# Eight input-projection tiles beside attention: half of the contraction as seven block products on sums

## What was changed

Tiles 4 to 11 are taken as four pairs. The first half of the contraction (blocks 0 to 3) of a pair is a two by two block matrix product: rows are the two tiles, the inner index is blocks 0 and 1 against blocks 2 and 3, and columns are the first and the second 516 tokens. It is done by seven block products, on four sums of weight blocks (`s_sum`, GpSimd) and four sums of input blocks (`t_raw_x`, made once from halves of x that are loaded again, scaled and summed before attention). Each sum is split into high and low again. The second half of the contraction is done plainly, into the same banks. A stage (one chunk of attention) takes a quarter of the tokens from each half, 258 columns, for both tiles: 7 block products of 6 matmuls and 4 plain ones of 12, that is 90 matmuls of 258 columns, where it took 72 of 344. Three banks serve four outputs; ScalarE copies one bank onto another (the seed), VectorE copies three partial results (`kept_done`) and adds them back, and GpSimd scales one tile of the pair by the row scale after. The convolution and some smaller VectorE work lie in other stages than before, and the gate tables are loaded later.

```diff
+N_GEMM = N_TILES - (ATT1 - ATT0)
+HALF, SUB = TT // 2, TT // 4
+BLOCKS = 8
...
+        T3, T2, T1, T4 = range(4)
+        t_raw_x = [by_k(t) for t in (mixT[:, 0, :], t_sums[:, TT:2 * TT], zT[:, 9, :], zT[:, 10, :])]
+        t_high_x = [by_k(t) for t in (mixT_r[:, 1, :], t_sums_r[:, 0:TT], x_r[:, 0:TT], x_r[:, TT:2 * TT])]
+        t_low_x = [by_k(t) for t in (mixT_r[:, 0, :], t_sums_r[:, TT:2 * TT], z_r[:, TT:2 * TT], z_r[:, 2 * TT:3 * TT])]
+        x_11 = by_k(x_ring[:, 0, :])
...
+        a11, a12, a21, a22 = quarters(w_stage[:, 0, :])
+        hq, lq, lqf = quarters(w_hi[:, 0, :]), quarters(w_lo[:, 0, :]), quarters(w_lo_f[:, 0, :])
+        more = quarters(t_sums_r[:, 2 * TT:2 * TT + 1024])
+        W1, W7, W6, W2, W5, W4, W3 = range(7)
+        s_high = hq + [more[0], more[1], z_r[:, 512:768]]
+        s_low = lq + [more[2], more[3], z_r[:, 768:1024]]
+        s_from = [a11, lqf[1], lqf[2], a12, a21, a22, a11]
+        Z_OF = {4: 2, 5: 3, 6: 4, 7: 5, 8: 6, 9: 7, 10: 2, 11: 3}
...
+            return ((0, 2, 1), (1, 0, 2), (2, 1, 0))[s % 3]
...
+            load_x_half(x_ring[:, 0, :], 0, 0)
+            load_x_half(t_sums[:, TT:2 * TT], 2, 1)
+            load_blocks(0)
+            sp.wait_ge(memsq_done, MT)
+            load_x_half(zT[:, 9, :], 0, 1)
+            sp.wait_ge(rstdp_done, NG)
+            load_x_half(zT[:, 10, :], 2, 0)
+            load_plain(0)
...
+            def block(bank, n, x, first):
+                hi, lo = s_high[n], s_low[n]
+                for k in range(2):
+                    wk = slice(k * P, (k + 1) * P)
+                    for part, (w, xx) in enumerate(((hi, x[0]), (hi, x[1]), (lo, x[0]))):
+                        last = pe.matmul(ps[:, bank, 0:SUB], w[:, wk], xx[:, k, :], start=(first and k == 0 and part == 0),
+                                         stop=(k == 1 and part == 2), skip_group_check=True)
+                return last
+            def plain(bank, v, cols):
+                for k in range(4):
+                    wk = slice(v * 512 + k * P, v * 512 + (k + 1) * P)
+                    for part, (w, xx) in enumerate(((w_hi, x_hi), (w_hi, x_lo), (w_lo, x_hi))):
+                        last = pe.matmul(ps[:, bank, 0:SUB], w[:, 1, wk], xx[:, 4 + k, cols], start=False,
+                                         stop=(k == 3 and part == 2), skip_group_check=True)
+                return last
...
+            def stage(s):
+                p, u = s // 2, s % 2
+                a, b, sub = at_a(s), at_b(s), slice(u * SUB, (u + 1) * SUB)
+                bx, by, bz = banks(s)
+                xa, xb = ((x_hi[:, k:k + 2, cols], x_lo[:, k:k + 2, cols]) for k, cols in ((0, a), (2, b)))
+                xc = (x_hi[:, 2:4, a], x_lo[:, 2:4, a])
+                def sums(t):
+                    return t_high_x[t][:, :, sub], t_low_x[t][:, :, sub]
+                if u == 0:
+                    scores(s)
+                pe.wait_ge(slow_done, 7 * p + 1)
+                if s == 0:
+                    pe.wait_ge(z_used, 3 * ATT0 - 2)
+                else:
+                    pe.wait_ge(ev_done, 4 * s - 2)
+                block(bx, W1, xa, True).then_inc(pr_done, 1)
+                if u == 1:
+                    scores(s)
+                pe.wait_ge(slow_done, 7 * p + 2)
+                if s == 0:
+                    pe.wait_ge(z_used, 3 * ATT0 - 1)
+                    pe.wait_ge(xlo_done, KT - XG + 1)
+                else:
+                    pe.wait_ge(ev_done, 4 * s)
+                block(bz, W7, sums(T3), True).then_inc(pr_done, 1)
+                pe.wait_ge(slow_done, 7 * p + 3)
+                pe.wait_ge(seed_done, s + 1)
+                if s == 0:
+                    pe.wait_ge(xlo_done, KT - XG + 2)
+                block(by, W6, sums(T2), False).then_inc(pr_done, 1)
+                pe.wait_ge(slow_done, 7 * p + 4)
+                block(bx, W2, xc, False)
+                pe.wait_ge(plow_done, 2 * p + 1)
+                plain(bx, 0, a).then_inc(pr_done, 1)
+                pe.wait_ge(slow_done, 7 * p + 5)
+                if s == 0:
+                    pe.wait_ge(xlo_done, KT - XG + 3)
+                pe.wait_ge(kept_done, 3 * s + 2)
+                block(by, W5, sums(T1), False).then_inc(pr_done, 1)
+                pe.wait_ge(slow_done, 7 * p + 6)
+                if s == 0:
+                    pe.wait_ge(xlo_done, KT - XG + 4)
+                block(bz, W4, sums(T4), False)
+                pe.wait_ge(plow_done, 2 * p + 2)
+                plain(bz, 1, a).then_inc(pr_done, 1)
+                pe.wait_ge(slow_done, 7 * p + 7)
+                pe.wait_ge(kept_done, 3 * s + 3)
+                block(bx, W3, xb, False)
+                for t in range(2):
+                    pe.wait_ge(pn_done, s * 4 + (2 + 2 * t))
+                    if s == 5 and t == 0:
+                        pe.wait_ge(sp_exp, 1)
+                    for n in range(4):
+                        last = pe.transpose(ps[:, 5 + t, n * P:(n + 1) * P],
+                                            probs[:, (4 * t + n) * P:(4 * t + n + 1) * P], ident[:, :])
+                    last.then_inc(pTp_done, 1)
+                plain(bx, 0, b).then_inc(pr_done, 1)
+                plain(by, 1, b).then_inc(pr_done, 1)
+                if u == 1:
+                    pe.wait_ge(pT_done, p * 4 + 4)
+                    if p > 0:
+                        pe.wait_ge(c_done, p)
+                    values()
...
+            def s_highs(p, forms):
+                act.wait_ge(w_in[0], 32 * (p + 2))
+                for n in forms:
+                    if n in (W7, W6, W5, W3):
+                        act.wait_ge(ssum_done, 4 * p + {W7: 1, W6: 2, W5: 3, W3: 4}[n])
+                    if p == 0:
+                        act.wait_ge(z_done, 9)
+                    else:
+                        act.wait_ge(pr_done, (2 * p - 1) * BLOCKS + {W1: 1, W7: 2, W6: 3, W2: 4, W5: 5, W4: 6, W3: 7}[n])
+                    act.activation(s_high[n], s_from[n], ACT.Copy).then_inc(shigh_done, 1)
...
+            s_highs(0, (W1,))
+            act.wait_ge(t_in, 64)
+            scale_x(t_raw_x[T2], 2)
+            scale_x(t_raw_x[T1], 0)
+            scale_x(x_11, 0)
+            scale_x(t_raw_x[T4], 2)
...
+            s_highs(0, (W5, W4, W3))
+            for t in (T3, T2, T1):
+                t_highs_x(t)
+            plain_highs(0)
...
+            def attention(s):
+                p, u = s // 2, s % 2
+                bx, by, bz = banks(s)
+                act.wait_ge(pr_done, BLOCKS * s + 1)
+                if s == 0:
+                    act.wait_ge(z_used, 3 * ATT0)
+                else:
+                    act.wait_ge(ev_done, 4 * s - 1)
+                act.activation(ps[:, by, 0:SUB], ps[:, bx, 0:SUB], ACT.Copy).then_inc(seed_done, 1)
+                if s == 0:
+                    t_highs_x(T4)
...
+                if u == 1 and p < 3:
+                    s_highs(p + 1, (W1, W7, W6, W2, W5, W4))
...
+            def s_sum(p, n):
+                to, x, y, op = ((lqf[1], a11, a21, ALU.subtract), (lqf[2], a22, lqf[1], ALU.subtract),
+                                (a21, a21, a22, ALU.add), (a11, a12, lqf[2], ALU.subtract))[n]
+                if n == 0:
+                    pool.wait_ge(w_in[0], 32 * (p + 2))
+                if n < 2:
+                    if p == 0:
+                        pool.wait_ge(z_done, 9)
+                    else:
+                        pool.wait_ge(pr_done, (2 * p - 1) * BLOCKS + 2 + n)
+                if n in (1, 3):
+                    pool.wait_ge(ssum_done, 4 * p + n)
+                pool.tensor_tensor(to, x, y, op).then_inc(ssum_done, 1)
+            def s_lows(p, forms):
+                for n in forms:
+                    pool.wait_ge(shigh_done, 7 * p + n + 1)
+                    pool.tensor_tensor(s_low[n], s_from[n], s_high[n].bitcast(F), ALU.subtract).then_inc(slow_done, 1)
...
+            def early_blocks(p):
+                s_sum(p, 0)
+                s_sum(p, 1)
+                s_lows(p, (W1,))
+                s_sum(p, 2)
+                s_sum(p, 3)
+                s_lows(p, (W7, W6, W2, W5, W4))
+            def by_rstd(s):
+                z = ab(zT[:, Z_OF[ATT0 + s // 2 * 2 + 1], :], s)
+                pool.wait_ge(ev_done, 4 * s + 4)
+                pool.tensor_tensor(z, z, ab(rstdB[:, :], s), ALU.mult).then_inc(rm_done, 1)
+            early_blocks(0)
+            s_lows(0, (W3,))
+            pool.wait_ge(tsum_done, 3)
+            pool.wait_ge(tscale_done, 8)
+            pool.tensor_tensor(t_raw_x[T4], t_raw_x[T4], t_raw_x[T2], ALU.subtract).then_inc(tscale_done, 1)
+            plain_lows(0)
...
+            evac(3, 0, mixT[:, 7, grp(0)])
+            dve.wait_ge(kvp_done, 1)
+            dve.wait_ge(tscale_done, 4)
+            dve.tensor_tensor(t_raw_x[T3], t_raw_x[T2], t_raw_x[T1], ALU.subtract).then_inc(tsum_done, 1)
+            dve.wait_ge(tscale_done, 6)
```

(139 more changed lines are left out.)

245 lines of the change are left out of this document (153 added, 92 removed).

## The program it belongs to

```
h = rmsnorm(x, g_pre)                       # 1024 prompt tokens and 8 sample tokens, 1024 wide
z = h @ w_in                                # 19 column tiles of 128: q, gc, xb, v, ga, gb, u
u, v, ga, xb, gb, q, gc = split(z)
k_mem, v_mem = rmsnorm(mem) @ w_mk, rmsnorm(mem) @ w_mv
out_c = softmax(q k_mem^T / 8) v_mem * silu(gc)          # 4 heads of 64, 256 memory tokens
out_b = rg_lru(causal_conv(xb)) * silu(gb)
out_a = u * (tril(w_s) vnorm(v) + b_s) * silu(ga)
y = x + rmsnorm(concat(out_a, out_b, out_c) @ w_out, g_post)
```

## Where the time went without the edit

| | |
|---|---|
| median of the runs | 375.35 us |
| the profiled execution | 375.22 us, span 373.5 us |
| granted TensorE clock, mean | 0.999 of full speed |
| busy in the span: TensorE, VectorE, ScalarE, GpSimd | 98%, 72%, 55%, 31% |
| attention with tiles 4 to 11 | about 64 to 180 us |
| there, 110 to 130 us of the span | TensorE 20.00 us busy, VectorE 15.00, ScalarE 7.78, GpSimd 5.22 |
| there, 190 to 210 us (tile 12 onward) | TensorE 20.00 us busy, VectorE 14.69 |
| 210 to 230 us | TensorE 20.00 us busy, VectorE 19.87 |

### Profiler output for the unedited kernel

How to read it: one execution, slowest core, us unless ns; L and a number is a source line. 1 busy time by engine, 2 the same in 40 slices (tenths; PEclk the granted TensorE clock), 3 DMA queues, 4 the chain that set the end, 5 groups by cost and what they waited for, 6 DMA issues and landing times. The chain is left out here.

```text
span 373.5 us, 5659 instructions
## 1 busy us (share of the span) xinstructions
PE 366.1 (98%) x2262; PEld 341.5 (91%) x2262; DVE 269.9 (72%) x354; ACT 204.2 (55%) x354; POOL 115.9 (31%) x62
## 2 busy tenths in 40 slices
PE   7999999999999999999999999999999999999994
PEld 7999889998999999899899998999998889988883
DVE  4998893422347656438646999688389999869986
ACT  6986823752452452456659923964749218470522
POOL 1031770361341220624185053502451673000000
PEclk9999999999999999999999999999999999999999
DMA  8995034521120142413310102612305014030353
GB/s 280 398 408 232 0 115 115 189 93 57 58 91 23 56 120 78 152 57 106 122 58 0 58 0 59 240 44 112 114 1 170 2 56 146 25 118 0 109 199 146
DMA packets 18938, 41.13 MB, mean 110 GB/s; under 512 B 4408, under 2 KB 8800, under 8 KB 18656
## 3 DMA queue, kind: packets, MB, share of 16 engines
q1 hardware_dynamic: 18768, 40.70, 31.4%
q10 hardware_dynamic: 144, 0.08, 0.1%
HBM read 35.90 MB, written 4.87 MB: 109 GB/s over the span
## 5 line engine op out<-in xcount | busy, mean ns | idle before, releaser
L486 PE MATMUL ps<-x_hi,w_hi 128*128 128x344 f32 x450 | 146.4, 325 | 0.0
L486 PE MATMUL ps<-x_hi,w_lo 128*128 128x344 f32 x450 | 143.8, 320 | 0.0
L486 PE MATMUL ps<-x_lo,w_hi 128*128 128x344 f32 x450 | 143.7, 319 | 0.0
L486 PEld LDWEIGHTS ps<-x_hi,w_hi 128*128 128x128 f32 x450 | 84.6, 188 | 3.2 <-issue 3.0
L1228 POOL TENSOR_TENSOR w_lo<-w_stage,w_hi 128x1024 fp32r<-128x1024 f32 x17 | 43.1, 2538 | 135.4 <-ACT w_hi L850 121.0
L486 PEld LDWEIGHTS ps<-x_lo,w_hi 128*128 128x128 f32 x450 | 84.6, 188 | 0.2
L486 PEld LDWEIGHTS ps<-x_hi,w_lo 128*128 128x128 f32 x450 | 84.6, 188 | 0.0
L1352 DVE TENSOR_TENSOR zT<-ps,rstdB 128x344 f32<-128x344 f32 x33 | 16.8, 513 | 34.7 <-PE ps L486 34.6
L850 ACT ACTIVATE w_hi<-w_stage 128x1024 fp32r<-128x1024 f32 x17 | 17.8, 1054 | 21.1 <-PE ps L486 21.1
L926 ACT ACTIVATE probs<-ps,negm 128x256 f32<-128x256 f32 x32 | 14.9, 472 | 11.2 <-DVE negm L1469 10.9
L939 ACT ACTIVATE probsT<-ps 128x512 f32<-128x512 f32 x8 | 4.8, 600 | 25.3 <-PE ps L619 25.3
(11 more groups left out here) (330 smaller groups left out, 795.2 us busy)
## 6 DMA issues: line engine op xcount, KB each, us to landing
w_stage<-in_w_tiles SPq DMA_DIRECT2D x17, 512.0 KB, 3.7
mixT<-in_xT SPq DMA_DIRECT2D x8, 516.0 KB, 8.5
x_ring<-in_x_all SPq DMA_DIRECT2D x6, 512.0 KB, 4.2
o_y<-zT SPq DMA_DIRECT2D x5, 512.0 KB, 2.9
zT<-in_w_mem SPq DMA_DIRECT2D x4, 512.0 KB, 11.9
cache<-in_kc SPq DMA_DIRECT2D x8, 256.0 KB, 3.1
cache<-in_vcT SPq DMA_DIRECT2D x8, 256.0 KB, 3.3
spread<-p_rows SPq DMA_DIRECT2D x16, 128.0 KB, 3.1
```

Of the source, the lines that this page charges most:

```text
L486: last = pe.matmul(ps[:, bank, 0:GN], w[:, slot, wk], xx[:, k, cols], start=(x == 0 and n == 0), stop=(x == KT - 1 and n == 2))
```

## Expected

TensorE was taken to bound the kernel where the change acts: 4.0 us saved in the stages, less 1.2 for the start and 0.5 for later stages, gives 2.3 us; forecast 373.0 us, range 371.0 to 376.2.

## Timing with the edit

Run time went up by 1.8%.

The changed kernel takes 382.48 us (median of four runs, 380.81 to 382.92) against 375.46 us before, a ratio of 1.0177 with a 95% interval of 1.0145 to 1.0209. It is slower by 7.0 us, where 2.4 us less had been forecast. The profiled execution took 382.92 us, with a span of 381.2 us.

What follows compares the result with a forecast made beforehand.

Steps and rivals of the forecast that it cites:

- The saving of 0.5 us a stage, 4.0 us in all: Attention stages: 90 matmuls at 120 ns (10.80 us) replace 72 at 157 ns (11.30 us), over eight stages.
- Three banks for four outputs: Strongest opposing case: TensorE waits every stage for seed, copy or evacuation, 0.7 us each; about 378 us; slower overall: 0.19.
- The first stage's TensorE loses 1 to 1.5 us: Start: VectorE's six microseconds of sums and low parts delay tile 3's last evacuation from 64.05 to about 66 us.
- about 1.2 us for a VectorE operation of 1032 columns: Before the first stage: VectorE's three input sums and two low parts were put at 1.2 us each.
- After attention TensorE stays the limit, so the rest passes on: Behind attention: the saving left after the losses, 2.3 us, was to reach the end of the kernel.
- 0.3 us in its text (0.5 in its sum): Later stages: perhaps 0.3 us lost where two convolution taps stand ahead of an evacuation; the sum subtracts 0.5.

## Looking back

### Why the prediction was wrong

The main cause: TensorE, which waited for nothing beside attention or in the tile after it before the change, now stands still twice, 4.0 us before the third product of the first stage and 2.6 us in the tile after attention, and behind each pause it runs at half clock, which takes 2.9 and 1.7 us more. That is 11.2 us lost against 3.9 us won. With the order of work changed so that both pauses go, and all of the new products kept, the kernel took 373.27 us, 2.1 us less than before the change.

- **The saving of 0.5 us a stage, 4.0 us in all, was right.** Matmuls of 258 columns stand 119.5 ns apart where 120 was estimated, and six stages together took 2.93 us less, 0.49 each. Three banks for four outputs, the way in which the forecast saw it fail, cost no stage behind the first anything that the profile shows.
- **"The first stage's TensorE loses 1 to 1.5 us" is the step that failed first; it named the right wait and mis-sized it: the stage lost 6.9 us.** The prediction saw that VectorE's sums and low parts, and GpSimd's fourth sum, would push the last evacuation of tile 3 back, and put it at about 66 us. It began at 69.73 us. Two things were missing. GpSimd's fourth sum was given 2.5 us (it took 2.40) but no place in GpSimd's queue: it stood behind six low parts of weight blocks and their sums and began only at 65.09 us. And about 1.2 us for a VectorE operation of 1032 columns is the time without GpSimd beside it. Together the two engines slow each other: GpSimd's low parts of 256 columns went from 0.74 to 1.73 us, VectorE's of 1032 columns from 1.22 to as much as 2.28 us. With VectorE's sums left out, two of GpSimd's low parts took 0.72 us each again, the pause was 1.9 us instead of 4.0, and the stage lost 2.2 us instead of 6.9; what is left of the pause is the place of the evacuation behind that sum and a low part. With five of GpSimd's low parts held back, VectorE's took 1.22 us. The Trainium skill, GPSIMD Engine Reference, section 1 (Specifications), says that GpSimd shares its SBUF interfaces with VectorE and contends with VectorE instructions that have two SBUF inputs; these runs agree, and show the cost on both sides.
- **The half clock was missing from the sum.** The granted clock was full in the whole page of before, and a wait was reckoned at its own length. After the pause of 4.0 us the clock was 0.50 until 76.6 us, 2.9 us lost. With the pause filled with 32 products that nobody uses the clock stayed full at the same place. The kernel before, with a wait of 4.8 us put into it, lost 6.65 us and had half clock for 4.6 us; with a wait of 1.4 us it lost 1.35 us and had none. The Trainium skill, TensorE: Matmul & The Clock Gate, Part 1, says that the throttled clock is the default and that activity releases it; these runs agree.
- **"After attention TensorE stays the limit, so the rest passes on" failed as well.** The prediction took off 0.3 us in its text (0.5 in its sum) for everything behind the first stage and did not follow the waits in the tile after attention. The change moved three of VectorE's sums of sample values from inside the last stage of attention to behind it, from 173.72 to 181.47 us. SyncE issues a DMA of probabilities only when the first of them has freed its buffer; a product of GpSimd waited 4.8 us for that DMA, a later sum of VectorE for the product, the close of the last pair of attention stood behind that sum, and TensorE waited 2.6 us for the close. This chain is read from the rows. Moving the close ahead of the late sum, and a scaling of GpSimd ahead of that product, took the wait away and 4.1 us from the time.
- **Not the cause:** the stretch around 210 to 230 us in which VectorE is busy nearly all the time. From the first transposes of the tile after attention to the last matmul it was 184.06 us before the change and 184.06 us with the order there repaired.
- **What is left.** The lowest version, with both pauses gone and the two engines kept apart, gains 2.3 us (372.98 against 375.26 us beside it), 1.6 us short of the 3.9 us of the stages. Its trace has them in the first stage, which takes 15.36 us from its scores to the next ones (64.11 to 79.47), where the third takes 13.74 us (93.53 to 107.27). Two waits there for GpSimd, of 0.17 and 0.61 us, are part of it. So a first stage about as dear as the forecast had it gives about the forecast time, but only in another order of work than the change had.

### What to carry to other kernels

On a kernel whose limiting engine never waits, a change that saves a per cent of that engine's work can lose more through one new wait than it wins, so the chain up to the first use of each new operand is to be timed with every engine that works beside it, and durations from rows where an engine worked alone are lower bounds. Where TensorE does stand still for long, the pause can cost more than its length (here pauses of 2.6 to 4.8 us did, one of 1.4 us did not); look at the granted clock behind it. An engine that takes its work in order passes one late DMA on to everything queued behind it, and the DMA can be late because work that frees its buffer was moved back on that same engine; so what TensorE waits for goes ahead of what can wait.

### What the runs showed of the hardware that was not expected

Filling a pause with useless products kept the clock full (1.00 from 66.5 to 74.8 us) where the idle pause left it at 0.50 for 5.8 us. VectorE and GpSimd slow each other on SBUF by a large factor: 0.74 to 1.73 us for GpSimd's subtraction of 256 columns, 1.22 to 2.28 us for VectorE's of 1032. With VectorE's sums left out, two of GpSimd's subtractions took 1.43 us together although VectorE emptied a PSUM bank beside them for 0.5 us (at 60.26 us). A pause of 4.8 us in the kernel before cost 1.9 us beyond its length, one of 1.4 us nothing beyond it; in the changed kernel even 2.6 us had a clock of 0.54 behind it for 3.7 us.
